# Hybrid attention and pool block on eight cores: a new order of the work before the steady stages

## The chip, the cores and the metric

The kernel runs on all 8 cores of one Trainium2 chip. Each core takes half of one of the four sequences. The metric is the device time in microseconds of the slowest core, the median of 3 runs.

## The reference, cut to what matters

```python
mod = c @ w_ada[l] + b_ada[l]
shift, scale, gate = jnp.split(mod, 3, axis=-1)
h = rms_norm(x, norm_g[l]) * (1.0 + scale[:, None, :]) + shift[:, None, :]
proj = h @ w_in[l]                                  # q | k | v | u | z
q = rms_norm(q, q_norm_g[l]);  k = rms_norm(k, k_norm_g[l])   # per head of 64
a_out = chunk_attention(q, k, v, rel_bias[l])       # own chunk of 64 and 8 to its left
p_out = multiscale_pool(u, w_pool[l], pool_scale[l])# trailing means, then a product per group
y = jnp.concatenate([a_out, p_out], axis=-1) * jax.nn.silu(z)
x = x + gate[:, None, :] * (y @ w_out[l])
# BATCH, SEQ, D_MODEL = 4, 8192, 1024; 8 heads; pool windows 2, 4, 8, 16
```

## The kernel before

A core works through tiles of 128 rows: tiles 0 to 3 are halo, for which k and v are needed (and u of tile 3), and tiles from 4 (NHALO) are its own. The front computes shift and scale from `w_ada`, loads the weights of the projections one after the other, and runs the halo tiles; then come stages, in which the products of tile a are mixed with the scores, softmax and value products of tile b = a - 1. The weights of u are not loaded ready: TensorE multiplies `w_uT` by the scaled pool weights (`fold_pool`, eight pieces, two banks in turn), and ScalarE casts each piece into `Wb` (`cast_u`); piece kc waits for the cast of piece kc - 2. Every engine runs its own fixed order of instructions, and semaphores join them. The loads of x, of the biases and of the gate's weights are issued by SyncE, those of the projections' weights by GpSimd. In the stage of tile 7 (TDMA) two products sum the gate over the partitions, and ScalarE copies them back.

Of the kernel before, what the change touches and what calls it, by code (L numbers as in the profile page):

```python
# [16 lines left out]
NHALO = 4  # L17
# [18 lines left out]
BYT, BQT, BKT, BHT = 0, 1, 3, 2  # L36
FIRST = {"v": 2, "u": 0, "out0": 2, "out1": 0, "z0": 1, "z1": 3, "conv": 2}
STEADY = TDMA + 3
GATE_BANK = (0, 3)
PAIRS = {"u": 3, "out0": 2, "out1": 3, "z0": 2, "z1": 3, "conv": 1}  # L40
LATER = {"v": 0, "u": 2, "out0": 1, "out1": 0, "z0": 3, "z1": 2, "conv": 0}

# [47 lines left out]
def build_program():  # L90
    nc = bass.Bass("TRN2", target_bir_lowering=False)

    def din(name, shape, dt=F32):
        return nc.dram_tensor(name, shape, dt, kind="ExternalInput").ap()
# [8 lines left out]
    w_uT = din("w_uT", [512, D])  # L103
    w_out = din("w_out", [D, D])
    biasT_d = din("biasT", [128, 3 * 1024])
    wpl_d = din("wpl", [128, 512])
    pscale = din("pscale", [1, 512])
    bands_d = din("bands", [128, 4 * 512], BF16)
    ident_d = din("ident", [128, 128], BF16)
    out = nc.dram_tensor("out", [TOWN, D], F32, kind="ExternalOutput").ap()  # L110
# [1 line left out]
    with ExitStack() as st:  # L112
# [71 lines left out]
        def nu(j):  # L184
            return j - NHALO + 2
# [44 lines left out]
        def at(name, j):  # L230
            return (PAIRS if j >= STEADY else LATER if by_dma(j) else FIRST)[name]
# [6 lines left out]
        def q_bank(j):  # L238
            return 0 if j >= STEADY else 1
# [9 lines left out]
            return at("out1" if j == NHALO + 1 else "conv", j)  # L249

        def u_bank(j):
            return at("v" if j == NHALO - 1 else "u", j)

        def h_bank(j):
            return 0 if j <= NHALO + 2 else BHT
# [4 lines left out]
        def k_bank(j):  # L260
            if j < NHALO:
                return (1, 3, 0, 2)[j]
            return 2 if j >= STEADY else BK
# [4 lines left out]
        def hT_of(j):  # L268
            return hT_halo if j == NHALO - 1 else hT[j % 3]
# [45 lines left out]
        def _(sp):  # L315
# [17 lines left out]
            def load_x(j):  # L333
                if j >= XR:
                    sp.wait_ge(S["h_set"], j - XR + 1)
                src = xh[j * 128:(j + 1) * 128, :] if j < NHALO else xo[(j - NHALO) * 128:(j - NHALO + 1) * 128, :]
                sp.dma_start(out=xt[j % XR][:], in_=src).then_inc(S["x_in%d" % (j % XR)], 16)
# [27 lines left out]
            load_x(4)  # L365
            sp.wait_ge(S["v_in0"], 16)
            sp.wait_ge(S["chunk_mm"], 9)
            sp.dma_start(out=wst, in_=wpl_d).then_inc(S["wpl_in"], 16)
            sp.dma_start(out=ps_bc, in_=pscale.partition_broadcast(128)).then_inc(S["wpl_in"], 16)
            for g in range(4):  # L370
                staged(16 + g, w_uT[g * 128:(g + 1) * 128, :])
            load_x(5)
            load_x(6)
            load_x(7)
            sp.wait_ge(S["q_in0"], 16)
            sp.wait_ge(S["modsum"], 4)
            sp.wait_ge(S["x_sq"], 4)
            sp.dma_start(out=biasT[:].rearrange("p a b -> p (a b)"), in_=biasT_d).then_inc(S["bias_in"], 16)
            sp.dma_start(out=bands[:], in_=bands_d).then_inc(S["band_in"], 16)
            sp.wait_ge(S["ng_set"], 1)  # L380
            sp.wait_ge(S["z_in0"], 16)
            for m in range(8):
                load_gate(m)
                if m == 3:
# [82 lines left out]
        def _(pe):  # L467
# [8 lines left out]
            def turn_h(j, b):  # L476
                pe.wait_ge(S["h_set"], j + 1)
                if j == 3:
                    pe.wait_ge(S["hT_set"], 2)
                elif j != 1:  # L480
                    take(b)
                for kc in range(8):
                    t = pe.transpose(out=h_turn(j)[:, kc * 128:(kc + 1) * 128], in_=hb[j % 2][:, kc * 128:(kc + 1) * 128], identity=ident[:])
                t.then_inc(S["h_turned"], 1)
                if j not in (1, 3):
                    held[b] = ("hT_set", j + 1)
# [41 lines left out]
            def turn_k(j):  # L528
                pe.wait_ge(S["kn_set"], j + 1)
                if j < NHALO:  # L530
                    if j >= 2:
                        pe.wait_ge(S["kT_set"], j - 1)
                    to = halo_kT(j)
                else:
                    take(BKT)
                    to = bank_bf[BKT][:, 0:512]
                    held[BKT] = ("kT_set", j + 1)
                for hp in range(4):
                    t = pe.transpose(out=to[:, hp * 128:(hp + 1) * 128], in_=qkn[(j % 2) * 2 + 1][:, hp * 128:(hp + 1) * 128], identity=ident[:])
                t.then_inc(S["k_turned"], 1)  # L540
# [184 lines left out]

            pe.wait_ge(S["ident_in"], 16)

            def key(j):
                pe.wait_ge(S["hT_set"], j + 1)
                proj(j, 1, k_bank(j), "k_mm", "kn_set", j + 1)  # L730
# [8 lines left out]

            turn_h(0, h_bank(0))  # L740
            turn_h(1, h_bank(1))
            key(0)
            key(1)
            turn_h(2, h_bank(2))
            turn_h(3, h_bank(3))
            key(2)
            key(3)
            turn_k(0)
            halo_value(0)
            turn_k(1)  # L750
            halo_value(1)
            turn_k(2)
            halo_value(2)
            turn_h(4, h_bank(4))
# [8 lines left out]
            fold_pool(3)  # L763
            turn_k(NHALO)
            fold_pool(4)
            proj(NHALO, 0, q_bank(NHALO), "q_mm", "qn_set", 1)
            fold_pool(5)
            fold_pool(6)
            fold_pool(7)
            turn_h(NHALO + 1, h_bank(NHALO + 1))  # L770
            proj(NHALO - 1, 3, u_bank(NHALO - 1), "u_mm", "u_set", 1)
            turn_q(NHALO)
            proj(NHALO, 3, at("u", NHALO), "u_mm", "u_set", 2)


            b, a = NHALO, NHALO + 1
            scores(b, 0)
            pe.wait_ge(S["hT_set"], a + 1)
            proj(a, 0, q_bank(a), "q_mm", "qn_set", no(a))
            proj(a, 1, k_bank(a), "k_mm", "kn_set", a + 1)  # L780
            scores(b, 1)
            proj(a, 2, at("v", a), "v_mm", "v_set", no(a))
            pv(b, 0)
# [49 lines left out]
            pv(b, 0)  # L833
            turn_y(c)
            proj(a, 2, at("v", a), "v_mm", "v_set", no(a))
            proj(a, 3, at("u", a), "u_mm", "u_set", nu(a))
            scores(b, 2)
            pv(b, 1)
            proj(a, 4, z_bank(a, 0), "z0_mm", "z0_set", no(a))
# [1 line left out]
            proj_zT(a, z_bank(a, 1))  # L841
            scores(b, 4)
            pv(b, 2)
            pe.wait_ge(S["gate_added"], 8)
            summed(GATE_BANK[0], gate_row[:, 0:512], "gatesum", "gate_set", 1)
            summed(GATE_BANK[1], gate_row[:, 512:1024], "gatesum", "gate_set", 2)
            pv(b, 3)
            conv(a)
            pv(b, 4)

            for s in range(OUT1, STEADY):
                a, b, c, nxt = stages(s)
# [89 lines left out]
        def _(act):  # L942
# [106 lines left out]
            stats(0)  # L1049
            stats(1)  # L1050
            stats(2)
            stats(3)
            copy_hT(0)
            act.wait_ge(S["cols_in"], 16)
            act.wait_ge(S["vones_set"], 1)
            act.wait_ge(S["eps_set"], 2)
            copy_hT(1)
            square_k(0)
            copy_hT(2)
            square_k(1)  # L1060
            copy_hT(3)
            square_k(2)
            stats(4)
            square_k(3)
# [16 lines left out]
            copy_kT(NHALO)  # L1081
            stats(NHALO + 2)
            cast_u(4)
            square_q(NHALO)
            cast_u(5)
            cast_u(6)
            cast_u(7)
            copy_hT(NHALO + 1)
            copy_u(NHALO - 1)
            copy_qT(NHALO)  # L1090
            copy_u(NHALO)
            for s in range(NHALO + 1, STEADY):
                a, b, c, nxt = stages(s)
                expo(b, 0)
                square_q(a)
                square_k(a)
                if c is not None and not by_dma(c):
                    copy_yT(c)
                expo(b, 1)
                copy_v(a)  # L1100
                copy_u(a)
                if s + 2 < NT:
                    stats(s + 2)
                if s == NHALO + 1:
                    copy_qT(a)
                expo(b, 2)
                if s == NHALO + 2:
                    tanh_z(b, 0)
                if s == TDMA:
                    tanh_z(a, 0)  # L1110
                if not by_dma(a) and s > NHALO + 1:
                    copy_qT(a)
                expo(b, 3)
                if s == NHALO + 2:
                    tanh_z(b, 1)
                if s == TDMA:
                    tanh_z(a, 1)
                if not by_dma(a):
                    copy_kT(a)
                if nxt is not None and not by_dma(nxt):  # L1120
                    copy_hT(nxt)
                j = gated(s)[-1]
                if s == NHALO + 1:
                    tanh_z(j, 0)
                expo(b, 4)
                if s == TDMA:
                    gate_half(0)
                    gate_half(1)
                elif s > NHALO + 1:
                    tanh_z(j, 0)  # L1130
                if s != TDMA:
                    tanh_z(j, 1)
# [25 lines left out]
        def _(dve):  # L1158
# [160 lines left out]
                h.then_inc(S["h_set"], 1)  # L1319
            for i in range(2):  # L1320
                dve.tensor_copy(out=shift_row[:, i * 512:(i + 1) * 512], in_=bank[2 + i][:, :]).then_inc(S["shift_set"], 1)
            dve.wait_ge(S["shift_set"], 2)
            dve.wait_ge(S["vones_set"], 1)
            dve.wait_ge(S["eps_set"], 2)
            scale_h(2)
            shift_h(2)
            scale_h(3)
            shift_h(3)
# [9 lines left out]
            norm_k(3)  # L1338
            for j in range(NHALO):
                dve.tensor_copy(out=Vaug[:, j, :, 64:65], in_=hv[:, 0:1].unsqueeze(1).to_broadcast([128, 8, 1])).then_inc(S["vone_set"], 1)  # L1340
            dve.wait_ge(S["wpl_in"], 16 * 2)
            dve.tensor_tensor(out=wps, in0=wst, in1=ps_bc, op=ALU.mult).then_inc(S["wps_set"], 1)
            sum_k(NHALO)
            norm_k(NHALO)
# [320 lines left out]
```

## Time and profile before

| what | value |
|---|---|
| median of 3 runs | 645.09 us (643.77 to 645.53) |
| the profiled execution | 645.31 us, span of the slowest core 643.8 us (cores 637.1 to 643.8) |
| TensorE busy (matmul) | 612.8 us, 95% of the span |
| VectorE, ScalarE, GpSimd busy | 78%, 56%, 35% |
| the chain that ended last | TensorE 81%, DMA 10%, VectorE 3%, issue 3% |
| DMA | 97.02 MB, mean 151 GB/s |

The page cuts the span into 40 slices of some 16 us; each digit is a busy share in tenths, and PEclk is the granted clock of TensorE in tenths of full speed.

```profile
PE   5769799999999999999999999999999999999996
PEclk9989899999999999999999999999999999999999
DMA  8999999493645545545465446454444444433323
```

In the first seven slices the DMA engines are nearly full and TensorE has gaps; from the seventh on TensorE is at 90% or more.

### The profile page before, as it was taken

To read this page: it belongs to the slowest core of one execution; us is meant where nothing else is said; L and a number is where in the kernel's file an instruction comes from. 1 tells how busy PE (TensorE), PEld (TensorE's weight loads), DVE (VectorE), ACT (ScalarE), POOL (GpSimd) and SP (SyncE) were. 2 spreads that over 40 slices of the span, in tenths; PEclk is the share of its full clock that TensorE was granted. 3 is DMA by queue.
4 is the path that set the end of the run, shared out by engine and by line. 5 is a ranking of instruction groups with operands and counts; after the bars stand their busy time and mean duration, and the time that the engine had idled before them with its cause. 6 is when DMAs were issued, how large, how long until landed. Compare 5 with 4: busy or idle time off the path is not lost.

```text
span 643.8 us, 17654 instructions; the slowest of 8 cores (637.1 to 643.8 us)
## 1 busy us (share of the span) xinstructions
PE 612.8 (95%) x5940; PEld 347.3 (54%) x5940; DVE 499.9 (78%) x687; ACT 361.7 (56%) x658; POOL 226.7 (35%) x261
## 2 busy tenths in 40 slices
PE   5769799999999999999999999999999999999996
PEld 2224555655455555555555555555555555555553
DVE  2665247986878888888888888888888888888786
ACT  0226457765556555566666656655566555565572
POOL 3124434454333333333333333333333333333210
PEclk9989899999999999999999999999999999999999
DMA  8999999493645545545465446454444444433323
GB/s 246 334 200 231 224 242 308 76 233 90 171 107 141 133 136 135 138 136 137 128 141 140 119 130 140 142 140 129 118 123 127 136 136 132 107 100 107 92 93 130
DMA packets 98927, 97.02 MB, mean 151 GB/s; under 512 B 79508, under 2 KB 79508, under 8 KB 98712
## 3 DMA queue, kind: packets, MB, share of 16 engines
q1 hardware_dynamic: 92136, 73.35, 43.1%
q0 software_dynamic: 6704, 22.55, 13.0%
q8 instruction: 50, 0.82, 0.5%
q14 instruction: 37, 0.30, 0.2%
HBM read 67.69 MB, written 16.78 MB: 131 GB/s over the span
## 4 chain that ended last, share of the span: by engine, by line
PE 81%; DMA 10%; DVE 3%; issue 3%; POOL 1%; SPq 1%; ACT 1%; DVEq 0%; ACTq 0%; POOLq 0%
PE bank L500 34%; PE bank L654 16%; PE bank L516 8%; PE Sc L507 6%; PE O L627 6%; DMA sb_Wb<-w_in 4%; DMA sb_shared<-w_ada 4%; PE Sc L599 3%; PE bank L599 2%; DMA sb_shared<-w_uT 2%; PE bank L553 1%; DVE sb_shared L1227 1%; PE O L599 1%; POOL sb_rq L1489 1%; PE O L695 1%
## 5 line engine op out<-in xcount | busy, mean ns | idle before, releaser
L500 PE MATMUL bank<-sb_Wb,sb_hT 128*128 128x512 bf16 x1096 | 259.9, 382 | 8.5 <-DMA sb_Wb<-w_in 5.6
L500 PEld LDWEIGHTS bank<-sb_Wb,sb_hT 128*128 128x128 bf16 x1096 | 101.0, 98 | 120.7 <-issue 13.3
L1028 ACT ACTIVATE sb_shared<-sb_shared 128x1024 bf16<-128x1024 f32 x96 | 102.5, 1069 | 58.8 <-DVE sb_shared L1227 58.4
L654 PE MATMUL bank<-sb_Wob,sb_late 128*128 128x512 bf16 x496 | 113.1, 379 | 0.9 <-DVE sb_qkn L1199 0.4
L1489 POOL TENSOR_TENSOR sb_rq<-sb_ssq,sb_mhalf 128x8 f32<-128x8 f32 x32 | 75.7, 2365 | 57.6 <-DVE sb_ssq L1176 57.6
L1505 POOL DMA_DIRECT2D out<-sb_xr x29 | 18.0, 620 | 175.4 <-DVE sb_xr L1269 175.4
L654 PEld LDWEIGHTS bank<-sb_Wob,sb_late 128*128 128x128 bf16 x496 | 45.8, 98 | 54.3 <-issue 1.6
L1262 DVE TENSOR_TENSOR sb_go<-bank,sb_gate 128x512 f32<-128x512 f32 x64 | 44.2, 690 | 32.3 <-PE bank L654 31.2
L1227 DVE TENSOR_TENSOR sb_shared<-bank,sb_biasT 128x1024 f32<-128x1024 f32 x53 | 64.4, 1216 | 0.6 <-PE bank L599 0.6
L1495 POOL TENSOR_TENSOR sb_rq<-sb_ssq,sb_mhalf 128x8 f32<-128x8 f32 x36 | 59.8, 1660 | 11.2 <-DVE sb_ssq L1182 10.3
L516 PEld LDWEIGHTS bank<-sb_hT,sb_Wb 128*128 128x128 bf16 x1024 | 59.5, 98 | 6.6
L516 PE MATMUL bank<-sb_hT,sb_Wb 128*128 128x128 bf16 x1024 | 62.4, 219 | 0.0
L1025 ACT ACTIVATE sb_shared<-Sc,sb_cols 128x256 bf16<-128x256 f32 x148 | 57.8, 479 | 4.4 <-PE Sc L599 4.3
L1227 DVE TENSOR_TENSOR sb_shared<-Sc,sb_biasT 128x1024 f32<-128x1024 f32 x43 | 52.4, 1218 | 7.3 <-PE Sc L599 7.1
L627 PEld LDWEIGHTS O<-sb_Vaug,sb_shared 128*128 128x128 bf16 x1280 | 49.0, 97 | 16.0 <-issue 1.4
L1500 POOL MEMSET sb_shared<- 64x256 bf16 x64 | 19.6, 306 | 99.6 <-ACT sb_shared L1025 99.6
L627 PE MATMUL O<-sb_Vaug,sb_shared 128*128 128x65 bf16 x1280 | 53.2, 193 | 0.5 <-ACT sb_shared L1028 0.4
L1213 DVE SCALAR_TENSOR_TENSOR sb_shared<-sb_shared,bank 128x512 f32<-128x512 f32 x64 | 43.9, 687 | 12.1 <-ACT sb_shared L1003 8.6
L507 PE MATMUL Sc<-sb_Wb,sb_hT 128*128 128x512 bf16 x208 | 49.1, 378 | 0.0
L965 ACT ACTIVATE sb_Vaug<-Sc 128x512 bf16<-128x512 f32 x26 | 15.5, 597 | 56.5 <-PE Sc L507 56.5
L1162 DVE SCALAR_TENSOR_TENSOR sb_xt<-sb_xt,sb_rstd,sb_gs 128x1024 f32<-128x1024 f32 x36 | 45.9, 1279 | 1.7 <-POOL sb_rstd L1476 1.7
L1269 DVE TENSOR_TENSOR sb_xr<-sb_go,sb_xr 128x512 f32<-128x512 f32 x63 | 43.0, 688 | 0.3 <-DVE sb_go L1262 0.3
(109 smaller groups left out, 779.9 us busy)
## 6 DMA issues: line engine op xcount, KB each, us to landing
sb_xt<-xo SPq DMA_DIRECT2D x32, 512.0 KB, 4.0
sb_xr<-xo SPq DMA_DIRECT2D x32, 512.0 KB, 4.5
out<-sb_xr POOLq DMA_DIRECT2D x29, 512.0 KB, 3.0
sb_shared<-w_ada SPq DMA_DIRECT2D x17, 512.0 KB, 10.4
sb_Wb<-w_in POOLq DMA_DIRECT2D x10, 512.0 KB, 13.4
sb_xt<-xh SPq DMA_DIRECT2D x4, 512.0 KB, 14.9
sb_shared<-w_uT SPq DMA_DIRECT2D x4, 512.0 KB, 12.9
sb_Wob<-w_ada SPq DMA_DIRECT2D x4, 512.0 KB, 15.9
```

Source lines behind the costliest of these rows:

```text
L500: m = pe.matmul(bank[b][:, :], lhsT=hT_of(j)[:, kc, :], rhs=Wb[:, n, kc, :], start=(kc == 0), stop=(kc == 7))
L507: m = pe.matmul(v_out(j), lhsT=hT_of(j)[:, kc, :], rhs=Wb[:, 2, kc, :], start=(kc == 0), stop=(kc == 7))
L516: m = pe.matmul(bank[b][:, c * 128:(c + 1) * 128], lhsT=Wb[:, 5, kc, c * 128:(c + 1) * 128], rhs=hT[j % 3][:, kc, :], start=(kc == 0), sto ...
L627: m = pe.matmul(O[:, par, hh * 128:hh * 128 + 65], lhsT=p_of(j, u)[:, k * 128:(k + 1) * 128], rhs=Vaug[:, slot, 2 * hh + par, 0:65], start ...
L654: m = pe.matmul(bank[b][:, :], lhsT=yT[j % NYT][:, kc * 128:(kc + 1) * 128], rhs=Wob[:, kc, n * 512:(n + 1) * 512], start=(kc == 0), stop= ...
L1025: e = act.activation(out=p_of(j, u)[:, par * 512 + i * 256:par * 512 + (i + 1) * 256], in_=score_bank(j, u, par)[:, i * 256:(i + 1) * 256] ...
L1028: act.activation(out=p_of(j, u), in_=sbb[(biased(j, u) - 1) % 2], func=AF.Exp).then_inc(S["p_set"], 1)
L1162: dve.scalar_tensor_tensor(out=xt[j % XR][:], in0=xt[j % XR][:], scalar=r, in1=gs_row[:], op0=ALU.mult, op1=ALU.mult).then_inc(S["h_scaled ...
L1227: dve.tensor_tensor(out=sbb[(n - 1) % 2], in0=score_pair(j, u), in1=biasT[:, u - 2, :], op=ALU.add).then_inc(S["s_biased"], 1)
L1262: dve.tensor_tensor(out=gated_out[n][:], in0=bank[out_bank(j, n)][:, :], in1=gate_row[:, n * 512:(n + 1) * 512], op=ALU.mult).then_inc(S[" ...
L1489: pool.tensor_tensor(out=rq[0][:], in0=ssq[0][:], in1=mhalf[:], op=ALU.pow).then_inc(S["q_r"], 1)
L1495: pool.tensor_tensor(out=rq[kbuf(j)][:], in0=ssq[kbuf(j)][:], in1=mhalf[:], op=ALU.pow).then_inc(S["k_r"], 1)
```

## The change

The first k products of tiles 0 and 1 and the v products are cut into halves, which follow the halves of the weights as they land. `w_pool` and `pool_scale` come in one load. The loads of x for tiles 6 and 7 wait for q's first weight half, and the gate's loads for z's second half instead of its first. All eight `fold_pool` pieces stand ahead of tile 4's q. Tile 4's u and tile 5's k stand ahead of `turn_q(4)` and of the first scores. ScalarE's order follows, with the statistics of tile 7 ahead of tile 5's copy of u. In the stage of tile 7, u goes to another bank and behind the second value product, and the two gate products use one bank, the second at the end of the stage.

```diff
-GATE_BANK = (0, 3)
+GATE_BANK = (3, 3)
...
         def u_bank(j):
+            if j == TDMA:
+                return at("v", j)
...
             sp.wait_ge(S["chunk_mm"], 9)
-            sp.dma_start(out=wst, in_=wpl_d).then_inc(S["wpl_in"], 16)
-            sp.dma_start(out=ps_bc, in_=pscale.partition_broadcast(128)).then_inc(S["wpl_in"], 16)
+            sp.dma_start(out=stage[4], in_=wpl_d).then_inc(S["wpl_in"], 16)
             for g in range(4):
                 staged(16 + g, w_uT[g * 128:(g + 1) * 128, :])
             load_x(5)
+            sp.wait_ge(S["q_in0"], 16)
             load_x(6)
             load_x(7)
-            sp.wait_ge(S["q_in0"], 16)
...
-            sp.wait_ge(S["z_in0"], 16)
+            sp.wait_ge(S["z_in1"], 16)
             for m in range(8):
                 load_gate(m)
...
+            def key_half(j, half):
+                b = k_bank(j)
+                if half == 0:
+                    pe.wait_ge(S["hT_set"], j + 1)
+                    take(b)
+                for kc in range(4 * half, 4 * half + 4):
+                    weights(j, 1, kc)
+                    m = pe.matmul(bank[b][:, :], lhsT=hT_of(j)[:, kc, :], rhs=Wb[:, 1, kc, :], start=(kc == 0), stop=(kc == 7))
...
+            def halo_value_half(j, half):
+                for kc in range(4 * half, 4 * half + 4):
+                    weights(j, 2, kc)
+                    m = pe.matmul(O[:, j % 2, :], lhsT=hT_of(j)[:, kc, :], rhs=Wb[:, 2, kc, :], start=(kc == 0), stop=(kc == 7))
...
-            key(0)
-            key(1)
+            key_half(0, 0)
+            key_half(1, 0)
             turn_h(2, h_bank(2))
+            key_half(0, 1)
+            key_half(1, 1)
             turn_h(3, h_bank(3))
             key(2)
             key(3)
+            halo_value_half(0, 0)
             turn_k(0)
-            halo_value(0)
+            halo_value_half(1, 0)
             turn_k(1)
-            halo_value(1)
+            halo_value_half(0, 1)
+            halo_value_half(1, 1)
...
             fold_pool(4)
-            proj(NHALO, 0, q_bank(NHALO), "q_mm", "qn_set", 1)
             fold_pool(5)
             fold_pool(6)
             fold_pool(7)
+            proj(NHALO, 0, q_bank(NHALO), "q_mm", "qn_set", 1)
             turn_h(NHALO + 1, h_bank(NHALO + 1))
             proj(NHALO - 1, 3, u_bank(NHALO - 1), "u_mm", "u_set", 1)
+            proj(NHALO, 3, at("u", NHALO), "u_mm", "u_set", 2)
+            pe.wait_ge(S["hT_set"], NHALO + 2)
+            proj(NHALO + 1, 1, k_bank(NHALO + 1), "k_mm", "kn_set", NHALO + 2)
             turn_q(NHALO)
-            proj(NHALO, 3, at("u", NHALO), "u_mm", "u_set", 2)
...
             scores(b, 0)
-            pe.wait_ge(S["hT_set"], a + 1)
             proj(a, 0, q_bank(a), "q_mm", "qn_set", no(a))
-            proj(a, 1, k_bank(a), "k_mm", "kn_set", a + 1)
             scores(b, 1)
...
-            proj(a, 3, at("u", a), "u_mm", "u_set", nu(a))
             scores(b, 2)
...
             pv(b, 2)
+            proj(a, 3, u_bank(a), "u_mm", "u_set", nu(a))
+            pv(b, 3)
             pe.wait_ge(S["gate_added"], 8)
             summed(GATE_BANK[0], gate_row[:, 0:512], "gatesum", "gate_set", 1)
-            summed(GATE_BANK[1], gate_row[:, 512:1024], "gatesum", "gate_set", 2)
-            pv(b, 3)
             conv(a)
             pv(b, 4)
+            summed(GATE_BANK[1], gate_row[:, 512:1024], "gatesum", "gate_set", 2)
...
             stats(2)
+            copy_hT(0)
             stats(3)
-            copy_hT(0)
...
             copy_hT(1)
+            copy_hT(2)
             square_k(0)
-            copy_hT(2)
+            copy_hT(3)
             square_k(1)
-            copy_hT(3)
...
             stats(NHALO + 2)
             cast_u(4)
-            square_q(NHALO)
             cast_u(5)
             cast_u(6)
             cast_u(7)
+            square_q(NHALO)
...
                 copy_v(a)
-                copy_u(a)
-                if s + 2 < NT:
+                if s == NHALO + 1:
+                    stats(s + 2)
+                if s != TDMA:
+                    copy_u(a)
+                if s > NHALO + 1:
                     stats(s + 2)
...
                 if s == TDMA:
+                    copy_u(a)
                     gate_half(0)
                     gate_half(1)
...
+            scale_h(2)
             dve.wait_ge(S["shift_set"], 2)
             dve.wait_ge(S["vones_set"], 1)
             dve.wait_ge(S["eps_set"], 2)
-            scale_h(2)
```

## Rows read from the trace of the kernel before

**Rows 1.** Timeline of TensorE: start us, us, line, operation, count, idle before.

```profile
76.85 1.86 PE L500 MATMUL bank<-sb_Wb,sb_hT 128*128 128x512 bf16 x4 [2.77 <-DMA sb_Wb<-w_in]
78.51 4.66 PE L695 MATMUL O<-sb_shared 128*128 128x128 f32 x24
...
98.65 1.89 PE L500 MATMUL bank<-sb_Wb,sb_hT 128*128 128x512 bf16 x8 [1.11 <-ACT sb_qT L996]
...
139.48 0.22 PE L553 MATMUL bank<-sb_bands,sb_ub 128*128 128x128 bf16 x1 [0.51 <-ACT sb_gate L1043]
```

**Rows 2.** Timelines of ScalarE (ACT) and of SyncE's DMA issues (SPq), same columns.

```profile
72.29 1.06 ACT L951 ACTIVATE sb_hb<-sb_xt 128x1024 bf16<-128x1024 f32 x1
...
53.45 2.20 SPq L337 DMA_DIRECT2D sb_xt<-xo  x3
...
73.09 0.33 SPq L378 DMA_DIRECT2D sb_biasT<-biasT  x1
```

**Rows 3.** DMA issues up to 150 us: count, KB each, median us to landing.

```profile
sb_biasT<-biasT SPq DMA_DIRECT2D x1, 1536.0 KB, 12.5
```

More of the change, by code:

```diff
@@ L105, in build_program @@
     biasT_d = din("biasT", [128, 3 * 1024])
-    wpl_d = din("wpl", [128, 512])
-    pscale = din("pscale", [1, 512])
+    wpl_d = din("wpl", [128, 1024])
     bands_d = din("bands", [128, 4 * 512], BF16)
@@ L726, in _ @@
             pe.wait_ge(S["ident_in"], 16)
+            def key_half(j, half):
[6 more added lines that the diff above has]
+                    m = pe.matmul(bank[b][:, :], lhsT=hT_of(j)[:, kc, :], rhs=Wb[:, 1, kc, :], start=(kc == 0), stop=(kc == 7))
+                if half == 1:
+                    m.then_inc(S["k_mm"], 1)
+                    held[b] = ("kn_set", j + 1)
+            def halo_value_half(j, half):
+                for kc in range(4 * half, 4 * half + 4):
+                    weights(j, 2, kc)
+                    m = pe.matmul(O[:, j % 2, :], lhsT=hT_of(j)[:, kc, :], rhs=Wb[:, 2, kc, :], start=(kc == 0), stop=(kc == 7))
+                if half == 1:
+                    m.then_inc(S["v_mm"], 1)
             def key(j):
@@ L1340, in _ @@
                 dve.tensor_copy(out=Vaug[:, j, :, 64:65], in_=hv[:, 0:1].unsqueeze(1).to_broadcast([128, 8, 1])).then_inc(S["vone_set"], 1)
-            dve.wait_ge(S["wpl_in"], 16 * 2)
+            dve.wait_ge(S["wpl_in"], 16)
             dve.tensor_tensor(out=wps, in0=wst, in1=ps_bc, op=ALU.mult).then_inc(S["wps_set"], 1)
@@ L1630 @@
     biasT = _bias_layout(f(rel_bias)[0])
-    wpl = np.ascontiguousarray(f(w_pool)[0].transpose(1, 0, 2).reshape(128, 512))
+    wpl = f(w_pool)[0].transpose(1, 0, 2).reshape(128, 512)
+    wpl = np.ascontiguousarray(np.concatenate([wpl, np.broadcast_to(f(pool_scale).reshape(1, 512), (128, 512))], axis=1))
     bcol = np.broadcast_to(f(rel_bias)[0][:, 0], (128, 8))
@@ L1639 @@
         "w_uT": np.ascontiguousarray(f(w_in)[0][:, 1536:2048].T),
-        "pscale": f(pool_scale).reshape(1, 512), "ident": ident,
+        "ident": ident,
     }
```

## The prediction

> Where the change acts first, between 64 and 89 us, TensorE is bound by loads and by its own order. It stands still for 2.77 us until q's second weight half lands, and only then runs pool folds 5 to 7, 4.66 us at a clock that the idle time has lowered [rows 1]. All eight folds now run first, so these 4.66 us could fall into that wait: at most 2.8 to 4 us come back.
>
> ScalarE stands against it. Its x statistics of tile 6, at 72.29 us without idle time before them, stay ahead of the cast of fold 4, for which fold 6 waits. x's loads went out at 53.45 us; tile 6's now goes out only behind q's first half, near 70 us if q meets fewer loads than before (its landing let the bias load go at 73.09) [rows 2]. The bias load, 1,536 KB in 12.5 us in the same crowd, prices 512 KB at about 4.2 us [rows 3]. I estimate that x lands at 74 to 75 us, and that statistics, cast, two folds and q end q's product near 81 us, against the 83.2 us (78.51 + 4.66) at which folds and q were both done. That leaves 1.5 us of the 4.
>
> The earlier half products of k and v save about 3 us before 55 us, but the fold still waits for its weights, so I credit nothing. With tile 5's k before the first scores, scores now wait some 0.8 us for q's copy; the statistics moved ahead of u's copy take back most of the 1.11 us wait at 98.65 us, and later bias sums start sooner: net 1.0 us. In tile 7's stage the 0.51 us wait on the gate copy goes [rows 1], but the second gate product now waits at the stage's end for a later copy: 0.4 us lost. Sum: 1.5 + 1.0 - 0.4 = 2.1 us, 645.1 to 643.0 us.
>
> The strongest way to a slower time is that tile 6's x lands 4 us later than I estimate, holding casts, folds, q and u together, for about 647 us. I expect 643.0 us, within 640.3 to 646.3 us; faster by over 0.3% has 0.48, within 0.3% 0.37, slower 0.15.

## The result, and the profile after

The changed kernel takes 653.21 us in the median of 5 runs (650.37 to 660.21), against 645.09 us before (643.77 to 738.93). In some runs of any of these kernels the cores of a die hold a lower clock and take longer, so every ratio and mean over runs in this document leaves those runs out, while medians and ranges are of all runs. The ratio here is 1.0117, with a 95% interval of 1.0091 to 1.0144. The kernel is slower by 1.2%, where 643.0 us and a range up to 646.3 us were forecast.

| what | before | after |
|---|---|---|
| the profiled execution | 645.31 us | 650.37 us |
| span of the slowest core (all cores) | 643.8 us (637.1 to 643.8) | 648.8 us (639.3 to 648.8) |
| TensorE busy | 612.8 us, 95% | 612.8 us, 94% |
| first scores of stage 6, slowest core | 104.08 us | 108.15 us |
| first scores of stage 8, slowest core | 140.17 us | 145.20 us |

("Stage 5" is the one in which tile 5 is projected, and so on; the stage of tile 7 is stage 7.) From stage 8's first scores to the end both spans have 503.6 us left. All that the change does on these two cores is done by then: 4.1 us are lost before stage 6, 1.0 us in stage 7. The first lines of the page of after, to be read as those of before:

```profile
PE   5779499999999999999999999999999999999996
PEclk9999899999999999999999999999999999999999
DMA  8998998495455554545455564644444545443333
```

TensorE's fifth slice (65 to 81 us) fell from 7 to 4 tenths. The same stretch in TensorE's timeline of the kernel after, the lines that answer to [rows 1]:

```profile
70.09 2.00 PE L695 MATMUL O<-sb_shared 128*128 128x128 f32 x16
80.53 3.71 PE L695 MATMUL O<-sb_shared 128*128 128x128 f32 x16 [8.44 <-ACT sb_Wb L1070]
84.07 1.89 PE L500 MATMUL bank<-sb_Wb,sb_hT 128*128 128x512 bf16 x8
...
102.66 1.89 PE L500 MATMUL bank<-sb_Wb,sb_hT 128*128 128x512 bf16 x8
...
143.49 0.22 PE L553 MATMUL bank<-sb_bands,sb_ub 128*128 128x128 bf16 x1 [0.54 <-ACT sb_ub L998]
```

The turning of tile 5's h, which stands right behind folds and q in both kernels, marks where they end, before and then after:

```profile
83.00 0.61 PE L483 MATMUL bank<-sb_ident,sb_hb 128*128 128x128 bf16 x8
```

```profile
85.80 0.61 PE L483 MATMUL bank<-sb_ident,sb_hb 128*128 128x128 bf16 x8
```

Folds 4 and 5 end at 72 us, and folds 6 and 7 start at 80.53, after 8.44 us in which TensorE waits for a cast of ScalarE. q starts only then, its weights long landed, and ends near 86 us. ScalarE's and SyncE's timelines, the lines that answer to [rows 2]:

```profile
78.75 1.06 ACT L974 ACTIVATE sb_hb<-sb_xt 128x1024 bf16<-128x1024 f32 x1 [7.54 <-DMA sb_xt<-xo]
```

```profile
70.88 0.51 SPq L378 DMA_DIRECT2D sb_biasT<-biasT  x1
```

The statistics of tile 6, which had no idle time before them at 72.29 us, now wait 7.54 us for x. The chain of waits of the same core (start us, us, what) shows the whole link from load to fold:

```profile
61.23 7.58 DMA sb_Wb<-w_in
...
68.94 9.62 DMA sb_xt<-xo
...
78.75 0.07 ACT sb_hb L974
...
79.90 0.49 ACT sb_Wb L1070
80.40 0.14 issue
80.53 3.71 PE O L695 x16
84.24 1.73 PE bank L500 x8
```

q's first half lands at 68.8 us, x of tile 6 goes out at 68.94 and takes 9.62 us; statistics, the cast of fold 4 and fold 6 follow at once. In the DMA issues, the line that answers to [rows 3] has also grown, from 12.5 us:

```profile
sb_biasT<-biasT SPq DMA_DIRECT2D x1, 1536.0 KB, 21.6
```

The cores differ in how late x comes, and their loss goes with it. From the timelines of all cores of the kernel after:

| core | 0 | 1 | 2 | 3 | 4 | 5 | 6 | 7 |
|---|---|---|---|---|---|---|---|---|
| x of tile 6 issued, us | 67.8 | 68.6 | 65.7 | 68.9 | 68.3 | 65.0 | 64.4 | 68.2 |
| its statistics start, us | 74.1 | 78.1 | 72.1 | 78.8 | 77.3 | 71.3 | 70.8 | 75.6 |
| TensorE's wait before fold 6, us | 3.7 | 8.0 | 2.1 | 8.4 | 7.1 | 1.7 | 1.6 | 5.4 |
| stage 6's first scores, us | 103.3 | 107.1 | 99.7 | 108.2 | 106.4 | 98.9 | 98.4 | 104.6 |

Stage 7 is longer by the same amount on every core. TensorE's timeline of before and then of after, the first scores of stages 7 and 8:

```profile
122.86 0.40 PE L599 MATMUL Sc<-sb_qT,sb_kT 64*128 64x128 bf16 x8
...
140.17 0.40 PE L599 MATMUL Sc<-sb_qT,sb_kT 64*128 64x128 bf16 x8
```

```profile
126.87 0.40 PE L599 MATMUL Sc<-sb_qT,sb_kT 64*128 64x128 bf16 x8
...
134.03 0.40 PE L599 MATMUL Sc<-sb_qT,sb_kT 64*128 64x128 bf16 x8 [0.57 <-ACT sb_shared L1048]
...
144.16 1.10 PE L683 MATMUL bank<-sb_gate,sb_ones 128*128 128x512 f32 x2
145.20 0.40 PE L599 MATMUL Sc<-sb_qT,sb_kT 64*128 64x128 bf16 x8
```

17.31 us became 18.33 us. The third scores now wait 0.57 us for ScalarE, since u no longer stands between, and the fourth and fifth 0.19 us each for VectorE. The wait of 0.51 us for the copy of the gate [rows 1] has gone, but at the same place there is one of 0.54 us for the copy of u, which now stands late (the last of the lines of TensorE above).

### The profile page after: what moved, and what is told of

It reads as the page before. It is cut to its first block, busy times and chain, and to the rows that moved or that the text cites. A ratio compares the mean times of both kernels' runs of the same rounds, so it can differ in the third digit from the quotient of the medians.

```text
span 648.8 us, 17653 instructions; the slowest of 8 cores (639.3 to 648.8 us)
## 1 busy us (share of the span) xinstructions
PE 612.8 (94%) x5940; PEld 347.6 (54%) x5940; DVE 499.1 (77%) x687; ACT 361.6 (56%) x658; POOL 226.8 (35%) x261
## 4 chain that ended last, share of the span: by engine, by line
PE 78%; DMA 10%; DVE 4%; issue 3%; POOL 2%; SPq 1%; ACT 1%; DVEq 0%; ACTq 0%; POOLq 0%
PE bank L500 32%; PE bank L654 16%; PE bank L516 8%; PE Sc L507 6%; PE O L627 6%; DMA sb_Wb<-w_in 3%; PE Sc L599 3%; PE bank L599 2%; DMA sb_shared<-w_ada 2%; DMA sb_xr<-norm_g 2%; DMA sb_shared<-w_uT 1%; DMA sb_xt<-xo 1%; PE bank L553 1%; DVE sb_shared L1254 1%; POOL sb_rq L1516 1%
## 5 line engine op out<-in xcount | busy, mean ns | idle before, releaser
L500 PE MATMUL bank<-sb_Wb,sb_hT 128*128 128x512 bf16 x1080 | 253.9, 379 | 0.1
L500 PEld LDWEIGHTS bank<-sb_Wb,sb_hT 128*128 128x128 bf16 x1080 | 99.4, 98 | 108.1 <-issue 0.8
L1527 POOL MEMSET sb_shared<- 64x256 bf16 x64 | 19.6, 307 | 98.7 <-ACT sb_shared L1048 98.7
L1217 DVE TENSOR_TENSOR sb_qkn<-bank,sb_rq 128x512 bf16<-128x512 f32 x32 | 22.1, 691 | 27.9 <-POOL sb_rq L1516 27.9
```

The source lines that it names most:

```text
L500: m = pe.matmul(bank[b][:, :], lhsT=hT_of(j)[:, kc, :], rhs=Wb[:, n, kc, :], start=(kc == 0), stop=(kc == 7))
```

## The experiments

Theory A: tile 6's x, sent out behind q's first weight half, lands late; ScalarE's statistics of it stand ahead of the cast of fold 4, and so hold folds 6 and 7 and everything behind them. The rivals: the new order on TensorE costs the time itself (B), or the order of loads does, whatever ScalarE does (C). The kernel before took 644.78 us in the median beside the first four runs, and 642.38 us on the chip of the last two, so kernels are compared by their ratios to it.

### The x loads put back

```diff
             load_x(5)
-            sp.wait_ge(S["q_in0"], 16)
             load_x(6)
             load_x(7)
+            sp.wait_ge(S["q_in0"], 16)
```

> The changed kernel, with the loads of x for tiles 6 and 7 issued again before the wait for q's first weight half. Theory A (the late load of tile 6's x holds ScalarE's statistics, which stand ahead of the cast of fold 4, and so folds 6 and 7, q, u and k): TensorE's wait before fold 6 (8.4 us in the changed kernel's profiled core) falls under 1 us, stage 6's first scores come 4 to 8 us earlier on the slowest core, and the time falls to 641 to 645 us. Rival B (the folds ahead of q, the halves and tile 5's k ahead of the scores cost the time themselves): it stays over 649 us.

Measured: 641.72 us, ratio 0.9962 (0.9945 to 0.9979). TensorE's and ScalarE's timelines of this kernel's slowest core, of 639.5 us:

```profile
72.80 2.02 PE L695 MATMUL O<-sb_shared 128*128 128x128 f32 x16 [0.79 <-ACT sb_Wb L1070]
74.66 1.89 PE L500 MATMUL bank<-sb_Wb,sb_hT 128*128 128x512 bf16 x8
...
83.49 0.40 PE L599 MATMUL Sc<-sb_qT,sb_kT 64*128 64x128 bf16 x8 [1.09 <-ACT sb_qT L1019]
```

```profile
71.02 1.06 ACT L974 ACTIVATE sb_hb<-sb_xt 128x1024 bf16<-128x1024 f32 x1
```

The wait before fold 6 is 0.79 us, the statistics wait for nothing, q follows the folds without a wait, and stage 6's first scores stand at 98.7 us instead of 108.2. All cores end within 1.5 us of each other (638.0 to 639.5). Moving two loads ahead of one wait turns the slower kernel into one faster than before, so theory B falls as the cause of the loss. The gain is that of the latest core alone: in the mean over the runs the slowest core ends at 640.3 us instead of 642.6, but the fastest at 638.2 instead of 637.4. So the new order still costs a core something where no load is late.

TensorE's clock follows. The columns here are the stretch, its length, busy us (and instructions) of TensorE, its weight loads, VectorE, ScalarE and GpSimd, then the granted clock, the DMA share and GB/s; first the kernel after, then the one with the x loads back:

```profile
72.00:76.00 4.00, 0.09 (x1) 0.00 (x0) 0.00 (x0) 0.00 (x0) 0.00 (x0) 1.00 1.01 207
76.00:80.00 4.00, 0.00 (x0) 0.00 (x0) 0.00 (x0) 1.25 (x3) 0.00 (x0) 0.65 1.01 214
80.00:84.00 4.00, 3.47 (x16) 3.50 (x17) 0.00 (x0) 1.47 (x3) 0.80 (x2) 0.50 1.06 250
```

```profile
72.00:76.00 4.00, 3.21 (x24) 2.51 (x24) 0.00 (x0) 2.34 (x6) 0.80 (x2) 1.00 1.09 229
76.00:80.00 4.00, 4.00 (x26) 2.07 (x25) 0.69 (x1) 2.11 (x3) 1.63 (x1) 1.00 0.98 254
```

After the idle 8.4 us the clock is at 0.50, so that folds 6 and 7 take 3.71 us instead of 2.02: another 1.7 us lost.

### The x loads and the stage of tile 7 put back

```diff
-GATE_BANK = (3, 3)
+GATE_BANK = (0, 3)
...
             proj(a, 2, at("v", a), "v_mm", "v_set", no(a))
+            proj(a, 3, at("u", a), "u_mm", "u_set", nu(a))
             scores(b, 2)
...
             pv(b, 2)
-            proj(a, 3, u_bank(a), "u_mm", "u_set", nu(a))
-            pv(b, 3)
             pe.wait_ge(S["gate_added"], 8)
             summed(GATE_BANK[0], gate_row[:, 0:512], "gatesum", "gate_set", 1)
+            summed(GATE_BANK[1], gate_row[:, 512:1024], "gatesum", "gate_set", 2)
+            pv(b, 3)
             conv(a)
             pv(b, 4)
-            summed(GATE_BANK[1], gate_row[:, 512:1024], "gatesum", "gate_set", 2)
```

> As before, and the stage of tile 7 is also put back (u ahead of its third scores and in its own bank, both gate products together, ahead of the fourth value product). The traces of all cores show that stage at 18.3 us in the changed kernel and 17.3 us in the kernel before. Theory A with that second loss: the stage takes 17.3 us again and the time is 1.0 us under the kernel with the x loads back alone, 640 to 644 us. If the 1.0 us were given back later by the later u, both would take the same.

Measured: 641.67 us, ratio 0.9949 (0.9930 to 0.9968), beside 641.72 us and 0.9962. The stage takes 17.3 to 17.4 us again on all cores, but TensorE's timeline of the slowest core goes on with a new wait:

```profile
134.57 0.40 PE L597 MATMUL Sc<-sb_qT,sb_kT 64*128 64x128 bf16 x8
135.91 3.61 PE L498 MATMUL bank<-sb_Wb,sb_hT 128*128 128x512 bf16 x16 [0.94 <-DMA sb_hT<-sb_hb]
139.45 0.40 PE L597 MATMUL Sc<-sb_qT,sb_kT 64*128 64x128 bf16 x8
```

Stage 8's first scores come at 134.57 us instead of 135.76, the second at 139.45 instead of 139.65: on this core the transposing DMA of tile 8's h takes most of the 1.0 us back. One other core waits 0.53 us for it, the other six do not wait. In the mean over runs and cores the span is 638.4 us instead of 639.2, so a core keeps some 0.8 us of the 1.0. In the time, which is that of the slowest core, the intervals overlap, and what the stage's order is worth there stays open between nothing and the 1.0 us.

### The late loads kept, the statistics behind the casts

```diff
             copy_kT(NHALO)
-            stats(NHALO + 2)
             cast_u(4)
...
             copy_u(NHALO - 1)
+            stats(NHALO + 2)
             copy_qT(NHALO)
...
-            x_rstd(NHALO + 2)
             q_rstd(NHALO)
+            x_rstd(NHALO + 2)
```

> The changed kernel with its late loads of x kept, but tile 6's statistics on ScalarE moved behind the casts of folds 4 to 7, behind q's squares and tile 3's u (GpSimd's power for it behind q's). Theory A as an order of ScalarE: the wait before fold 6 falls under 1 us although x still lands near 75 to 79 us, and the time falls to 641 to 645 us. Rival C (the load order itself costs, since the DMA engines are full): the wait goes but other waits for loads replace it, and the time stays over 649 us.

Measured: 645.04 us, ratio 1.0024 (1.0001 to 1.0046). The long wait before fold 6 is gone on every core, and stage 5's first scores come at 81.7 to 83.0 us, as early as with the x loads back. Then, on the slowest core, VectorE and TensorE:

```profile
93.16 1.22 DVE L1254 TENSOR_TENSOR sb_shared<-Sc,sb_biasT 128x1024 f32<-128x1024 f32 x1 [4.12 <-DMA sb_biasT<-biasT]
```

```profile
94.53 0.61 PE L599 MATMUL Sc<-sb_qT,sb_kT 64*128 64x128 bf16 x8 [3.53 <-DVE sb_shared L1254]
```

The biases, which now stand behind two loads of x, take 22.1 us to land (13.0 with the x loads back) and hold the first bias sum. Two other cores wait 1.5 us for z's weights instead. So ScalarE's order is the larger part (1.0117 to 1.0024). The order of loads alone, theory C, is a smaller part (1.0024 to 0.9962), and the time did not stay over 649 us, as C would have had it.

### The late loads alone, in the kernel before

```diff
+            sp.wait_ge(S["q_in0"], 16)
             load_x(6)
             load_x(7)
-            sp.wait_ge(S["q_in0"], 16)
```

> The kernel before, with only the loads of x for tiles 6 and 7 moved behind the wait for q's first weight half. Theory A: tile 6's statistics wait some 5 to 8 us for x, fold 6 waits with them, but here q stands ahead of it and fills part of that; 646 to 649 us. Rival B: 644 to 645.5 us, as the kernel before.

Measured: 649.86 us, ratio 1.0076 (1.0052 to 1.0101). ScalarE and TensorE of the slowest core:

```profile
80.47 1.06 ACT L951 ACTIVATE sb_hb<-sb_xt 128x1024 bf16<-128x1024 f32 x1 [9.66 <-DMA sb_xt<-xo]
```

```profile
73.86 1.65 PE L500 MATMUL bank<-sb_Wb,sb_hT 128*128 128x512 bf16 x4 [2.21 <-DMA sb_Wb<-w_in]
75.31 1.92 PE L695 MATMUL O<-sb_shared 128*128 128x128 f32 x8
82.25 3.75 PE L695 MATMUL O<-sb_shared 128*128 128x128 f32 x16 [5.02 <-ACT sb_Wb L1047]
```

That is a little over the expected 646 to 649 us. The loss appears without anything else of the change; here q stands ahead of the folds, so that the wait is 5.0 us instead of 8.4. q's own weights were hardly sooner: it still waited 2.21 us for them.

### z's loads behind tile 6's x

```diff
+            pool.wait_ge(S["x_in2"], 16 * 2)
             load_weights(4, ("z_in0", "z_in1"))
             load_weights(5, ("z_in2", "z_in3"))
```

> The changed kernel with its late loads of x, but GpSimd issues z's four weight loads only once tile 6's x has landed. In the changed kernel x took 9.6 us from issue to landing on the slowest core, with z's loads issued at the same time. Theory A1 (z's 2 MB shares the DMA engines with x and doubles its time): x lands 4 to 6 us after its issue, the wait before fold 6 falls from 8.4 us to 3 to 5 us, and the time falls to 645 to 650 us unless z then comes too late. Rival (x's time does not depend on z's loads: q's second half, tile 7's x and the other cores' loads fill the engines): x still takes 8 to 10 us and the time stays at 651 us or more.

Measured: 646.29 us, ratio 1.0062 (1.0046 to 1.0077). The chain of waits and TensorE's timeline of the slowest core:

```profile
67.39 5.70 DMA sb_xt<-xo
```

```profile
75.06 3.75 PE L695 MATMUL O<-sb_shared 128*128 128x128 f32 x16 [3.93 <-ACT sb_Wb L1070]
```

x takes 5.70 us instead of 9.62 and the wait before fold 6 is 3.93 us instead of 8.44. So 3.9 of the 9.6 us go with z's four loads, which the changed kernel issues at the same moment. On this core x also went out 1.6 us earlier (67.39 against 68.94 us), and TensorE was through with folds 4 and 5 1.0 us earlier.

### The folds ahead of q alone, in the kernel before

```diff
-            proj(NHALO, 0, q_bank(NHALO), "q_mm", "qn_set", 1)
             fold_pool(5)
             fold_pool(6)
             fold_pool(7)
+            proj(NHALO, 0, q_bank(NHALO), "q_mm", "qn_set", 1)
...
-            square_q(NHALO)
             cast_u(5)
             cast_u(6)
             cast_u(7)
+            square_q(NHALO)
```

> The kernel before, with only the order changed in which folds 5 to 7 stand ahead of tile 4's q on TensorE, and their casts ahead of q's squares on ScalarE. Loads, halves of k and v, tile 5's k and the stage of tile 7 as before. If the folds fill the wait for q's weights, as the prediction's first step has it: the slowest core's wait of 2.8 us shrinks to under 1 us, and the time falls by 1.5 to 4 us, to 641 to 643.5 us. If the gain that the kernel with the x loads put back shows (641.7 us) comes from the single pool load and the halves instead: within 1 us of the kernel before.

Measured: 644.05 us, ratio 1.0031 (1.0016 to 1.0045): slower, where 1.5 to 4 us of gain were expected. TensorE of the slowest core:

```profile
75.62 1.89 PE L500 MATMUL bank<-sb_Wb,sb_hT 128*128 128x512 bf16 x8
...
82.03 0.38 PE L524 MATMUL bank<-sb_ident,sb_qkn 128*128 128x128 bf16 x4 [2.35 <-DVE sb_qkn L1190]
82.25 3.16 PE L500 MATMUL bank<-sb_Wb,sb_hT 128*128 128x512 bf16 x8
```

q no longer waits for weights, but `turn_q`, which had three folds between it and q, now waits 2.35 us for q's norm on every core. In the kernel before, one of the eight cores (of 637.1 us) had no wait for q's weights, and one only 0.3 us; such a core has nothing to fill and pays all the same. The u product behind the wait takes 3.16 us instead of 1.89. In the changed kernel tile 4's u and tile 5's k stand in that place.

## Why the prediction was wrong

The main cause of the slower time is the load of tile 6's x. The change sends it out behind q's first weight half, and ScalarE's statistics of that tile stand ahead of the cast of fold 4, for which TensorE's fold 6 waits. On the slowest core x went out at 68.94 us and landed 9.62 us later, and TensorE stood still for 8.44 us before fold 6. With the loads of x alone put back, the changed kernel takes 641.72 us, a ratio of 0.9962 to the kernel before instead of 1.0117. With that load order alone in the kernel before, the ratio is 1.0076.

The prediction added up three terms. What they came to, on the slowest cores of the two profiled executions (stage n is the one in which tile n is projected):

| term | forecast | measured |
|---|---|---|
| folds and tile 4's q, to the turning of tile 5's h | 1.5 us gained | 2.8 us lost (start at 83.00, now 85.80 us) |
| from there to stage 6's first scores | 1.0 us gained | 1.3 us lost (21.08 to 22.35 us) |
| stage 7 | 0.4 us lost | 1.0 us lost (17.31 to 18.33 us) |
| sum | 2.1 us gained | 5.1 us lost (the spans, 643.8 and 648.8 us, differ by 5.0) |

The step that failed is the landing of x. The prediction saw the mechanism and put x's issue near 70 us, which was right (68.94 us). But it priced the 512 KB at 4.2 us, a third of the 12.5 us of the bias load of three times the size, and had x at 74 to 75 us. It landed at 78.56 us on the slowest core, and over the cores it took 6.2 to 9.8 us from issue to use. The view of the kernel before that had the bias load's 12.5 us also had the loads of 512 KB (median us to landing, up to 150 us):

```profile
sb_Wb<-w_in POOLq DMA_DIRECT2D x10, 512.0 KB, 13.4
sb_xt<-xo SPq DMA_DIRECT2D x9, 512.0 KB, 13.6
```

(That is the time from issue to landing, and each load has others issued around it.) They took as long as the load of three times their size: with several loads outstanding, the time to landing did not go by the size of one. In the changed kernel z's four weight loads, 2 MB, go out from GpSimd at 68.57 us. With them held back until x had landed, x took 5.70 us, TensorE's wait fell to 3.93 us and the ratio to 1.0062. So 3.9 us of the 9.62 go with z's loads, and the 5.70 us left are still over the 4.2. The Trainium skill says (DMA: Bandwidth & Descriptors, SWDGE vs HWDGE vs iDMA) that transfers issued by GpSimd and by SyncE enter different queues of the same DMA engines, which serve them in turn; by that rule x shares with z, and this pair of runs agrees, 9.62 against 5.70 us.

The other points:

- The gain of 1.5 us was also not what its own figures give: an end of q near 81 us against 83.2 us is 2.2 us. The 0.7 us do not change the outcome.
- It named a landing 4 us later as the strongest way to a slower time, "about 647 us", and gave slower 0.15. x came just so, some 4 us after the estimate, and the profiled execution took 650.37 us. The price of that way left out what idle time does to the clock: after 8.4 us without work TensorE's granted clock was 0.50, the 1.2 GHz level, and folds 6 and 7 took 3.71 us instead of 2.02. The Trainium skill (TensorE: Matmul & The Clock Gate, What's actually happening) describes an array whose clock is halved when it is idle and given back with activity; the rows agree, 0.50 between 80 and 84 us and 0.99 in the next 4 us. The other two terms, which came out 2.9 us worse than forecast together, are most of what is left.
- It credited 1.5 us to the folds ahead of q, since they fill q's wait for weights. The wait is filled, but that order alone in the kernel before made it slower (1.0031): q's norm was then not ready for its transposes, 2.35 us on every core. With the x loads back the whole change brought 0.38%; what share of that is the folds' order was not tried.
- It expected 1.0 us net around stage 5. The 1.11 us wait before z's product went, but the first scores wait 1.09 us for q's copy (0.8 was forecast), the third scores wait 0.38 us for ScalarE, and the second value product waits 0.62 us for GpSimd. From stage 5's first to stage 6's first scores the time fell by 1.62 us (16.86 to 15.24), while tile 5's k (1.73 us) had moved out of it, so that with the new wait ahead of it the order loses 1.3 us. It loses 1.2 us also in the kernel with the x loads back (22.3 us).
- In stage 7 it counted 0.4 us lost; every core shows 1.0 us. The wait of 0.51 us for the gate's copy went as forecast, but one of 0.54 us for u's copy took its place, and three scores wait 0.95 us together. In the faster kernel with the x loads back, putting the stage back as well brought a core 0.8 us in the mean; the ratio went from 0.9962 to 0.9949, with intervals that overlap.
- It credited nothing to the half products of k and v. What part of the 0.38% with the x loads back is theirs, the single pool load's or tile 5's k was not tried, and stays open.

The loss is larger in the median than in the profiled execution, 8.1 against 5.1 us, since that was the fastest of the five. In it the statistics of tile 6 started between 70.8 and 78.8 us on the eight cores, and from stage 8's first scores on all of them have 503.6 to 504.2 us left, so the time is that of the core that got its x last. Which cores are late changes from run to run (the slowest was core 3 in two runs and core 5 in the three others). That x came still later in those is likely, but no trace of them shows it.

## What to carry to other kernels

Before a load is delayed, find its first reader and what stands behind that reader in its engine's order. Here it was a statistic that could run 8 us later without a wait of TensorE for it (with it behind the casts), and it held the casts, then TensorE, then the clock. A load's price is not its size over that of another load in the same crowd: look at what loads of its own size took there, count what every queue sends out in the same 2 us, and with 8 cores take the slowest core's. And an order that fills one wait takes the cover from another: look at what the moved work stood between.

## What the runs showed of the hardware that was not expected

- The same 512 KB load took 9.62 us from issue to landing on the slowest core with 2 MB of another engine's loads issued in the same moment, and 5.70 us without them.
- The three cores that issued this load 2.5 to 2.9 us before z's (at 64.4 to 65.7 us, z's at 67.4 to 68.2) had it in 6.3 us; of the five that issued it within 0.8 us of z's, one needed 6.2 us and four 7.4 to 9.8 us. A difference of 4.5 us between cores at the issue became 8 us at the landing.
- The three cores whose wait before fold 6 was 1.6 to 2.1 us then ran folds 6 and 7 in 2.02 us, the five whose wait was 3.7 to 8.4 us in 3.4 to 3.7 us.
- With no late load in the way, the spread of the cores' spans in the profiled execution was 1.5 us (638.0 to 639.5), against 6.7 us before and 9.5 us after.
